# Merging three norms into the blocks before them, and router, dispatch and first splits into the last projection's block

### Which function is being tuned?

```python
for l in range(DEPTH):                     # DEPTH = 2
    hp, hs = modulate(xp, norm_mix[l], sh1p, sc1p), modulate(xs, norm_mix[l], sh1s, sc1s)   # first, third norm
    mp, ms = mixer(hp), mixer(hs)          # layer 0: Fourier + attention; layer 1: pooling + RWKV-7; ends in @ w_out
    xp, xs = xp + g1p * mp, xs + g1s * ms
    hp, hs = modulate(xp, norm_ffn[l], sh2p, sc2p), modulate(xs, norm_ffn[l], sh2s, sc2s)   # second, fourth norm
    xp, xs = xp + g2p * ffn(hp), xs + g2s * ffn(hs)   # layer 0: dense SwiGLU; layer 1: moe_swiglu

def modulate(x, g, shift, scale):          # rmsnorm: x * rsqrt(mean(x * x) + eps) * g
    return rmsnorm(x, g) * (1.0 + scale) + shift

def moe_swiglu(x, router_w, router_b, wg, wu, wd):
    t = x.reshape(b * n, dm)
    logits = (t @ router_w).astype(jnp.float32) + router_b.astype(jnp.float32)   # 8 experts
    top_v, top_i = lax.top_k(logits, TOP_K)                                       # TOP_K = 2
    top_g = jax.nn.softmax(top_v, axis=-1)
    combine = jnp.sum(jax.nn.one_hot(top_i, N_EXPERTS) * top_g[..., None], axis=1)
    for e in range(N_EXPERTS):
        out = out + combine[:, e:e + 1] * swiglu(t, wg[e], wu[e], wd[e])
```

### Which lines change?

The block of the first norm is gone: its squares, root, scaling and transposes stand in the block that computes the first modulation, and the activations are loaded after four of its eight weight slices. The second norm stands in the block of the first output projection, `mixed_normed`, which finishes tile 0, then 1, then 2, and gates, adds, squares, scales and turns them one after another; VectorE takes two of the six adds. `routed` now begins with the second output projection, made in the same way, and goes on with the fourth norm and the router. In it the first four weight slices of the first expert are split during the projection, the first six are loaded, and the rows of the first item are gathered with 24 products of a 0/1 matrix instead of a read of the dispatch table. The block no longer waits until the indirect stores have landed; `experts` waits for that ahead of its first read of the table, and ahead of its first five down loads. Several buffers share memory: two of eight gate/up slots with the mixed rows, the down slots with `front`.

```diff
-                modulation_loads(R, sp)
+                modulation_loads(R, sp, range(0, X_AFTER))
                 sp.dma_start(R.X[:, 0, :], R.I["x_prompt"][0]).then_inc(R.x_loaded, 16)
                 sp.dma_start(R.X[:, 1:3, :], R.I["x_sample"][0].rearrange("(t p) d -> p t d", p=P)).then_inc(R.x_loaded, 16)
+                modulation_loads(R, sp, range(X_AFTER, KT))
...
+                    if k == KT - 1:
+                        pe.wait_ge(scaled, TT)
+                        for i in range(KT):
+                            nc.tensor.transpose(prompt_cols(i), XN[:, 0, i * P:(i + 1) * P], R.ident[:, :])
+                            for t in (1, 2):
+                                mm = nc.tensor.transpose(latent_cols(i)[:, (t - 1) * P:t * P], XN[:, t, i * P:(i + 1) * P], R.ident[:, :])
+                        mm.then_inc(x_turned, 1)
                     pe.wait_ge(R.mod_loaded[k], 16)
...
+                tables_for(R, ACT.Sqrt, 1)
+                act.wait_ge(R.x_loaded, 32)
+                for t in range(TT):
+                    nc.scalar.activation(XN[:, t, :], R.X[:, t, :], ACT.Square, accum_out=ss[:, t:t + 1]).then_inc(squares, 1)
+                act.wait_ge(mean, 1)
+                nc.scalar.activation(rt[:, :], ms[:, :], ACT.Sqrt).then_inc(root, 1)
+                act.wait_ge(rstd, 1)
+                for t in (0, 2):
+                    nc.scalar.activation(XN[:, t, :], R.X[:, t, :], ACT.Copy, scale=rs[:, t:t + 1]).then_inc(scaled, 1)
...
+                act.wait_ge(x_turned, 1)
+                act.wait_ge(written, 1)
+                for k in range(4):
+                    for c, cols, out in ((0, slice(0, SEQ), prompt_cols(k)), (1, slice(SEQ, TOK), latent_cols(k))):
+                        nc.scalar.activation(R.HT[:, k, cols], out, ACT.Identity, bias=R.shift_col[:, 0, k, c:c + 1], scale=R.scale_col[:, 0, k, c:c + 1])
...
-                    mixed(R, 0, ahead=first_tiles)
-        normed(R, 1)
+                    mixed_normed(R, ahead=first_tiles)
...
+def mixed_normed(R, ahead):
...
+        turn_bank = (6, 0, 2)
+        ORDER = [(k, t) for k in range(KT - 2) for t in range(TT)] + [(6, 0), (6, 1), (7, 0), (6, 2), (7, 1), (7, 2)]
...
+                for u in (0, 1, 2, 4):
+                    x = R.X[:, u // 2, (u % 2) * BANK:(u % 2 + 1) * BANK]
+                    pool.wait_ge(gated, u + 1)
+                    nc.gpsimd.tensor_tensor(x, x, Y[:, u % 2, :], ALU.add).then_inc(added_pool, 1)
...
+                for k, t in ORDER:
+                    s, tok = k % OUT_SPLIT, slice(t * P, (t + 1) * P)
+                    if t == 0:
+                        pe.wait_ge(o_low, k + 1)
+                        pe.wait_ge(m_low, k + 1)
+                    for h in range(2):
+                        out, cols = R.B[2 * t + h][:, :], slice(h * BANK, (h + 1) * BANK)
+                        nc.tensor.matmul(out, MH[:, s, tok], OH[:, s, cols], start=(k == 0), stop=False)
+                        nc.tensor.matmul(out, MH[:, s, tok], OL[:, s, cols], start=False, stop=False)
+                        mm = nc.tensor.matmul(out, ML[:, s, tok], OH[:, s, cols], start=False, stop=(k == KT - 1))
                         if k == KT - 1:
                             mm.then_inc(done, 1)
-                        elif u == 5:
-                            mm.then_inc(w_used, 1)
+                    if t == TT - 1 and k < KT - 2:
+                        mm.then_inc(o_used, 1)
+
+                for t in range(TT):
+                    pe.wait_ge(scaled, t + 1)
+                    for h in range(2):
...
+                def square(t):
+                    act.wait_ge(added_pool, (2, 3, 4)[t])
+                    if t:
+                        act.wait_ge(added_dve, t)
+                    nc.scalar.activation(XN[:, t, :], R.X[:, t, :], ACT.Square, accum_out=ss[:, t:t + 1]).then_inc(squares, 1)
+
+                square(0)
+                square(1)
+                act.wait_ge(means, 1)
+                nc.scalar.activation(rt[:, 0:1], ms[:, 0:1], ACT.Sqrt).then_inc(roots, 1)
+                square(2)
+                act.wait_ge(means, 2)
+                nc.scalar.activation(rt[:, 1:3], ms[:, 1:3], ACT.Sqrt).then_inc(roots, 1)
+                for t in range(TT):
+                    act.wait_ge(turned, 2 * t + 1)
+                    c = min(t, 1)
+                    for k in range(4):
+                        nc.scalar.activation(R.HT[:, k, t * P:(t + 1) * P], R.B[turn_bank[t]][:, k * P:(k + 1) * P], ACT.Identity,
+                                             bias=R.shift_col[:, 1, k, c:c + 1], scale=R.scale_col[:, 1, k, c:c + 1])
+
             @block.vector
...
+                for u in range(4):
+                    gate(u)
+                add(3)
+                mean(0, 1)
+                gate(4)
+                gate(5)
+                add(5)
+                rstd(0, 1, 1)
+                scale(0)
+                mean(1, 3)
+                rstd(1, 3, 2)
+                scale(1)
+                scale(2)
+                for t in range(TT):
+                    dve.wait_ge(turned, 2 * t + 2)
+                    c = min(t, 1)
+                    for k in range(4, KT):
+                        v.tensor_scalar(R.HT[:, k, t * P:(t + 1) * P], R.B[turn_bank[t] + 1][:, (k - 4) * P:(k - 3) * P],
+                                        R.scale_col[:, 1, k, c:c + 1], R.shift_col[:, 1, k, c:c + 1], ALU.mult, ALU.add)
 
...
-            mixed(R, 1, ahead=lambda sp: mixed_loads(R, sp, 1, (1, 2)))
-
+        moe(R)
...
-            R.H = sb1("normed_by_token", [P, TT, D])
+        w_out, sb1 = local(R)
+        with w_out:
             router_buffers(R, sb1)
-
-            def first_loads(sp):
-                router_loads(R, sp)
-
-                first_expert(R, sp)
-
-            normed(R, 3, ahead=first_loads)
+            mixed_buffers(R, sb1, 1)
             routed(R)
         experts(R)
...
+            @block.sync
+            def _(sp):
+                mixed_loads(R, sp, 1, (1, 2))
+                first_expert(R, sp, range(RAW - 2))
+                router_loads(R, sp)
+
+                sp.wait_ge(turned3, 2 * TT)
+                first_expert(R, sp, range(RAW - 2, RAW))
...
-                for f in range(DOWN_RAW):
-                    down_load(R, pool, 0, f)
+                for n, u in enumerate((0, 1, 2, 4)):
+                    x = R.X[:, u // 2, (u % 2) * BANK:(u % 2 + 1) * BANK]
+                    pool.wait_ge(gated, u + 1)
+                    nc.gpsimd.tensor_tensor(x, x, Y[:, u % 2, :], ALU.add).then_inc(added_pool, 1)
...
-                        pool.indirect_dma_start(R.dispatch, bass.IndirectOffsetOnAxis(R.place[:, at:at + 1], 0), R.H[:, t, :], None)\
-                            .then_inc(dispatched, 16)
-                pool.wait_ge(dispatched, 16 * 2 * TT)
+                        pool.indirect_dma_start(R.dispatch, bass.IndirectOffsetOnAxis(R.place[:, at:at + 1], 0), H[:, t, :], None)\
+                            .then_inc(R.dispatched, 16)
...
+                nc.tensor.matmul(R.B[6][:, 0:P], ones[:, :], before[:, :], start=True, stop=True).then_inc(slots_summed, 1)
+                pe.wait_ge(slots_out, 1)
...
+                turn(0)
+                turn(1)
+                pe.wait_ge(gated, 6)
                 pe.wait_ge(dve_done, dve_at("one"))
-                for t in range(TT):
-                    for k in range(KT):
...
+                logits(0)
+                turn(2)
+                logits(1)
+                logits(2).then_inc(pe_done, pe_inc("logits"))
+                by_token(0)
+                by_token(1)
...
+                by_token(2)
+
+                pe.wait_ge(t_out, 2 * TT)
+                pe.wait_ge(dve_done, dve_at("own2"))
+                for h in range(2):
+                    for i in range(4):
+                        for t in range(TT):
+                            k = 4 * h + i
+                            mm = nc.tensor.matmul(R.B[6 + h][:, i * P:(i + 1) * P], H[:, t, k * P:(k + 1) * P], chosen[:, t, :],
+                                                  start=(t == 0), stop=(t == TT - 1))
+                    mm.then_inc(first_rows, 1)
 
...
+                    if k >= KT - 1 - SPLIT and k < KT - 1:
+                        u = k - (KT - 1 - SPLIT)
+                        act.wait_ge(R.e_w_in[u], 16)
+                        nc.scalar.activation(R.e_high[:, u, :], R.e_w[u], ACT.Copy).then_inc(R.e_high_ready, 1)
...
+                for h in range(2):
+                    act.wait_ge(first_rows, h + 1)
+                    nc.scalar.activation(R.rows_high[:, 4 * h:4 * h + 4, :], R.B[6 + h][:, :].rearrange("p (k n) -> p k n", n=P), ACT.Copy)\
+                        .then_inc(R.g_high, 1)
...
+                    if k >= KT - 1 - SPLIT and k < KT - 1:
+                        u = k - (KT - 1 - SPLIT)
+                        dve.wait_ge(R.e_high_ready, u + 1)
```

(80 more changed lines are left out.)

302 lines of the change are left out of this document (211 added, 91 removed).

### What did one profiled run look like?

The page is one execution under the profiler, slowest core; times in us unless marked ns, Lnnn a source line. Parts: engine busy times, 40 slices in busy tenths (PEclk is TensorE's granted clock), DMA queues, the critical chain, the costliest instruction groups (busy, mean ns, idle before and its releaser), DMA issues. The chain is left out here.

```text
span 1716.6 us, 33698 instructions
## 1 busy us (share of the span) xinstructions
PE 1509.3 (88%) x13397; PEld 1230.5 (72%) x13397; DVE 1157.1 (67%) x1540; ACT 748.3 (44%) x1141; POOL 270.4 (16%) x282
## 2 busy tenths in 40 slices
PE   4789999699999997989999998885699999999981
PEld 0556666599999996576776777765577888888861
DVE  0159882489877736576777777642587888889874
ACT  2112223443332333352352452223576777778762
POOL 3321110242222220110101101012001111011111
PEclk6889997899999988999999998885799999999996
DMA  8795641088776512201101010016688999999984
GB/s 311 217 326 184 203 181 49 9 276 270 227 223 193 169 48 75 81 7 43 32 23 42 7 43 4 4 61 243 266 319 322 349 368 373 391 386 365 367 305 144
DMA packets 157568, 322.07 MB, mean 188 GB/s; under 512 B 13171, under 2 KB 104645, under 8 KB 151301
## 3 DMA queue, kind: packets, MB, share of 16 engines
q1 hardware_dynamic: 129734, 201.32, 32.8%
q0 software_dynamic: 26416, 114.28, 19.5%
q10 hardware_dynamic: 1296, 4.72, 0.7%
HBM read 299.15 MB, written 24.25 MB: 188 GB/s over the span
## 5 line engine op out<-in xcount | busy, mean ns | idle before, releaser
L2943 DVE TENSOR_TENSOR gate_up_low<-expert_gate_up,gate_up_high 128x1408 fp32r<-128x1408 f32 x147 | 231.6, 1620 | 21.0 <-ACT gate_up_high L2865 20.7
L2865 ACT ACTIVATE gate_up_high<-expert_gate_up 128x1408 fp32r<-128x1408 f32 x147 | 197.7, 1373 | 33.6 <-PE banks L2761 26.3
L2759 PE MATMUL banks<-gate_up_high,gathered_high 128*128 128x512 f32 (+1 forms) x432 | 166.9, 386 | 11.5 <-DVE gate_up_low L2943 11.2
L2761 PE MATMUL banks<-gate_up_high,gathered_low 128*128 128x512 f32 (+1 forms) x432 | 164.3, 380 | 0.0
L2760 PE MATMUL banks<-gate_up_low,gathered_high 128*128 128x512 f32 (+1 forms) x432 | 164.1, 380 | 0.0
L2939 DVE TENSOR_TENSOR down_low<-expert_down,down_high 128x1024 fp32r<-128x1024 f32 x99 | 118.8, 1220 | 52.8 <-ACT down_high L2858 52.6
L2858 ACT ACTIVATE down_high<-expert_down 128x1024 fp32r<-128x1024 f32 x99 | 102.2, 1051 | 77.6 <-PE banks L2761 62.9
L1303 DVE SCALAR_TENSOR_TENSOR mod_sums<-next_mod_w,silu_cond,mod_sums 128x2048 f32<-128x2048 f32 x48 | 125.5, 2661 | 2.4 <-DMA mod_sums<-in_mod_b 2.4
L1152 PE MATMUL banks<-ffn_in_high,gate_up_w_high 128*128 128x384 f32 x352 | 119.0, 338 | 4.2 <-DVE ffn_in_low L1284 4.2
L2652 POOL DMA_DIRECT2D expert_down<-in_moe_w_down x99 | 53.4, 540 | 431.7 <-DVE down_low L2939 405.4
L1154 PE MATMUL banks<-ffn_in_high,gate_up_w_low 128*128 128x384 f32 x352 | 118.7, 337 | 0.0
(11 more groups left out here) (405 smaller groups left out, 3334.0 us busy)
## 6 DMA issues: line engine op xcount, KB each, us to landing
expert_gate_up<-in_moe_w_up SPq DMA_DIRECT2D x76, 704.0 KB, 8.1
expert_gate_up<-in_moe_w_gate SPq DMA_DIRECT2D x76, 704.0 KB, 7.9
expert_down<-in_moe_w_down POOLq DMA_DIRECT2D x99, 512.0 KB, 5.8
next_mod_w<-in_mod_w POOLq DMA_DIRECT2D x24, 1024.0 KB, 5.2
late_w<-in_mod_w POOLq DMA_DIRECT2D x16, 1024.0 KB, 5.4
front<-in_ffn_w_gate SPq DMA_DIRECT2D x22, 512.0 KB, 6.1
front<-in_ffn_w_up SPq DMA_DIRECT2D x22, 512.0 KB, 5.6
normed_by_channel<-in_ffn_w_down SPq DMA_DIRECT2D x22, 512.0 KB, 6.3
```

Of the source, the lines that this page charges most:

```text
L2759: nc.tensor.matmul(out, a[0], b[0], start=first, stop=False)
L2761: return nc.tensor.matmul(out, a[1], b[0], start=False, stop=last)
L2865: nc.scalar.activation(WH[:, u % SPLIT, :], raw[:, u % RAW, :], ACT.Copy).then_inc(high, 1)
L2943: v.tensor_tensor(WL[:, u % SPLIT, :], raw[:, u % RAW, :], WH[:, u % SPLIT, :], ALU.subtract).then_inc(low, 1)
```

### How fast was the old version?

| what | before |
|---|---|
| median of three runs | 1715.37 us (1711.71 to 1716.49) |
| profiled execution, its span | 1718.27 us, 1716.6 us |
| busy: TensorE, VectorE, ScalarE, GpSimd | 88%, 67%, 44%, 16% |
| mean granted clock | 0.921 |
| moved over the experts' stage, per slice of the span | 319 to 391 GB/s |
| square of a tile, ScalarE (128 x 1024) | 1.04 us |
| scaling of a tile: ScalarE, VectorE | 1.14, 0.75 us |
| gate product on VectorE, add on GpSimd (128 x 512) | 0.69, 1.24 us |
| one k of the projection, 18 products | 4.08 us |
| its splits: ScalarE 1.06 + 0.51, VectorE 1.23 + 0.55 | 1.57, 1.78 us |
| split of an expert weight slice: ScalarE, VectorE | 1.37, 1.62 us |
| 24 transposes of the fourth norm; 27 logit products | 4.35 us; 11.7 us |
| last indirect store issued to end of `routed`, first expert row read | 1202.4 to 1208.1 us |
| experts' stage: first product to end of span | 1218.2 to 1716.6 us |

### What happened to the run time?

The kernel now needs 1.4% less time.

The changed kernel takes 1691.74 us (1690.39 to 1694.94, four runs) against 1715.93 us (1711.71 to 1719.36, four runs): a ratio of 0.9858, 95% interval 0.9842 to 0.9873, which is 24 us. The forecast was 1682 us, with a range of 1672 to 1693. The profiled execution took 1690.39 us, with a span of 1688.1 us.

What follows compares the result with a forecast made beforehand. Serial chains with TensorE mostly idle, not throughput, were taken to bound the kernel in the three stretches touched. The terms 3 + 7 + 24 - 1 = 33 us gave 1682 us, range 1672 to 1693.

Steps and rivals of the forecast that it cites:

- the third term: Last projection product to first expert product, 62.5 us before: first expert product at 38.5, so 24 us less.
- parallel chain: Before the experts, beside the indirect stores ending at 37 us: the 24 selecting products and their split end at 36.
- The first term: First norm, up to the Fourier products: norm work done while modulation weights arrive, columns about 6 us later; 3 us gained.
- The second term: Second norm, last projection product to first FFN product, 20.3 us before: tiles written at about 9, not 17; 7 us gained.
- The strongest rival: Experts' stage: late down loads and shared slots starve it by 4 us or more per item, about 1720 us; slower 0.02.
- the 1 us set aside for the late loads: Five down loads moved from an idle stretch to the experts' start may give back 1 to 2 us; 1 subtracted.

Runs made afterwards that it cites:

- the last part alone: The kernel before with only second output projection, fourth norm, router, dispatch and first splits in one block, experts fed from it: 1697.34 us, ratio 0.9895.

### Why was the prediction right, and where it was too large?

- **The main cause.** The time fell by 24 us because serial chains at three stage boundaries, with TensorE mostly idle, became shorter: to the first Fourier product by 1.8 us, from the first projection to the dense FFN from 20.3 to 14.4, and from the second projection to the first expert from 62.5 to 46.1. With the last part alone in the old kernel the time fell by 18.0 us (ratio 0.9895), with the second norm alone by 5.8, with the first by 1.5, not clear of zero. Within their intervals they add up, and between the boundaries the traces before and after differ by little: 1.3 us from the first FFN product to the end of the second projection, and 1.3 the other way in the experts' stage. TensorE's busy time stayed at 1509 to 1510 us.
- **That boundaries bound the kernel** in these stretches was right, and so was the order of the three gains. The forecast was 3 + 7 + 24 - 1 = 33 us; 24 were measured. The time, 1691.74 us, lies 10 us above the centre and only 1.3 below the upper end of the range; that it still lies inside is partly luck, since all three terms were too large.
- **The failed step is the size of the third term, 24 us, of which 16.4 came.** It counted the wait for the indirect stores' landing as gone, and put the next block's first product 1.5 us behind the last store's issue. The store's issue ended at 1185.04, GpSimd began the experts' block at 1190.66, and TensorE, which waits for no landing, at 1191.04. With the first item read from the table again, SyncE's read left 4.8 us after the last store's issue with the wait for the landing included: taking this wait out of TensorE's way saved nothing, as the block's end lasts as long. (The forecast put the wait at 6.7 us; of these 1.0 was the last store's issue itself, and 5.7 came behind it.) The first product stood 6.0 us behind the last store's issue, not 1.5: 4.5 of the missing 7.6 us.
- **The other 3.1 us were lost on the way to that store.** The third tile was scaled 8.0 us after the last projection product's start instead of 5.7: the product of slot numbers stands behind the projection on TensorE, and ScalarE's first square behind its copy (without that copy, in the second norm's block, it is 6.9). So the logits ended at 23.2 instead of 20.5. The routing behind them took 0.7 us more than counted, with the rank products at a granted clock of 0.50, 3.9 us long where they had been 2.5; the six stores took 0.3 less. With the stores moved into the experts' block the first product came only 0.8 us sooner, since the chain through the selecting products ended nearly as late.
- **That parallel chain was mis-sized too**: the split of the selected rows ended 42.9 us after the last projection product's start, not 36. The 24 selecting products took 7.5 us, with 48 records in the trace, where 24 transposes of the fourth norm had taken 4.35: 0.31 us each against 0.18. The Trainium skill, "FP8 and Floating Point Precision", TensorE Precision Notes, says that true FP32 takes four passes through the array. The trace shows two records for each of these products, and no run here counts passes. Reading the first item from the table instead lengthened the boundary by 7.4 us, to 53.5, so the products still pay.
- **The first term, 3 us, came to 1.8, and by another way than counted.** The modulation columns came 4.6 us later, not 6, and the writes by channel ended 4.8 us earlier (41.8 instead of 46.6); a short block boundary behind them would have given over 4 us. But GpSimd's bias stores held the block: their last issue ended at 39.7 and the Fourier products started at 46.6. With the stores moved to the next block they started at 42.1. In the kernel before, the same issue had ended at 42.9 and the products started at 48.4. So the forecast left out this hold, and that the term came near is in part two errors against each other.
- **The second term, 7 us, came to 5.9.** Counted from the last product's start, the third tile was scaled at 6.9 us and written at 11.2, not at 5.7 and 9. By the forecast's own figures, written at 9 where the norm's block had ended at 17, the term should have been 8.
- **The strongest rival did not come about.** It was that the late down loads and the shared slots would starve the experts' stage. The stage took 497.1 us from first product to end against 498.4, so the 1 us set aside for the late loads was not lost either. The splits moved into the second projection fitted: from its first third-pass product to its last it took 35.0 us instead of 34.2. That it can be starved was seen elsewhere: with SyncE's loads behind the wait for the landing it took 505.7 us and the kernel 1710.7.

### What carries over to other kernels?

A merged block ends with its slowest engine: before counting a wait as removed, look which engine issues DMAs last before the boundary, and add the time from that issue to the next block, which the old trace already shows (42.9 to 48.4 us at the first norm; 1202.4 to 1208.1 before the experts, there with the wait for the landing in the program). Price matrix products by rows of products of the same type, not by transposes of the same shape. Work that is pushed off a boundary has to be followed to the next one; here two such moves that did shorten a boundary made the kernel 19 us slower.

### What did the runs show of the hardware?

- **GpSimd holds a block's end after its last DMA issue.** From the end of the issue to GpSimd's first instruction in the next block it was 5.1 us (77.15 to 82.22), 5.3 (1193.75 to 1199.05), 5.6 (1185.04 to 1190.66), 5.9 (42.88 to 48.81, kernel before) and 7.3 (39.72 to 46.99). Without such issues the next block started 0.3 us after the last operation, at the first norm and at the dense FFN; the experts' first product stood 2.0 us behind it. Before the experts GpSimd's own program waits for the landing too; TensorE's does not in the changed kernel, and it began 6.0 us after the issue. With the indirect stores issued in the experts' block they landed 3.3 us after the last issue, less than the hold. In the five cases the core's DMA traffic ends at about 81, 1197, 1188, 47 and 45 us, and the next block's first instruction comes 1 to 3 us later. That a block's end lasts until GpSimd's transfers have landed, with a fixed part behind it, fits this; no run separated the two.
- **An add on VectorE waits for a GpSimd add that has begun.** A 128 x 512 add of two SBUF operands takes VectorE 0.69 us alone and 1.20 to 1.26 beside a GpSimd add, and ends 0.55 us after that add ends, in all four cases. The GpSimd add, which began first each time, lasts 1.26 to 1.30 us, against 1.24 in the kernel before. Gate products, with one operand in PSUM, kept 0.64 to 0.69 us beside the same adds. The Trainium skill, "SBUF — State Buffer", SBUF: two separate sides, calls the port pair of the two an exclusive lock, taken for the whole operation by the one that starts first, where VectorE's operation has two SBUF inputs and GpSimd's reads SBUF. The 0.55 us and the unslowed gate products agree.
- **The attention stage varies with the same code.** In the seven profiled runs whose Fourier block issues six bias stores it took 233.7 to 243.2 us, with no order by kernel, but with one by the granted clock: 0.91 in the three longest (240.2, 240.6 and 243.2 us, the kernel before among them), 0.92 to 0.94 in the four others. The 23 runs of the kernel before in one set span 1711.26 to 1721.79 us and go the same way: the three at a mean clock of 0.927 took 1712.86 to 1713.38, the two at 0.922 took 1718.42 and 1721.79. Of the 28.5 us between the first two profiled spans, 3.8 are from this stage, and the runs of single parts do not tie them to the change. What sets the clock was not tried. A difference of one or two microseconds is better read from the gap it belongs to than from a median.
